# Dilated-window attention: the third pattern accumulated in PSUM on the second, reciprocals and quotients in quarters

### What is the reference?

```python
DILATED_PATTERNS = ((128, 1), (512, 4), (2048, 16))

def _dilated_attention(q, k, v):
    outs, lses = [], []
    for window, dilation in DILATED_PATTERNS:
        o, lse = _dilated_window_branch(q, k, v, window, dilation)   # 129 keys p + dilation*j, |j| <= 64
        outs.append(o)
        lses.append(lse)
    w = jax.nn.softmax(jnp.stack(lses, axis=0), axis=0)
    return jnp.einsum('pbsh,pbshd->bshd', w, jnp.stack(outs, axis=0))

    attn = _dilated_attention(q, k, v).reshape(B, S, A)
    attn = attn * jax.nn.silu(g_a.astype(jnp.float32))
```

### What does the change do?

The groups of a head become 8: four of dilation 1, and four, one for each residue r modulo 4, that hold two blocks of dilation 4 and then two of dilation 16 (residues r, r+4, r+8, r+12 modulo 16). All four blocks accumulate into the same pair of banks. Within residue r the token of dilation 16 with residue r+4k and index m stands in column 4m+k, so its products are written to every fourth column, and the product with ones is written through a rearranged view. VectorE then adds each of these four groups into `accN` and `accD`. Ln, Exp and the quotient are made on four pieces of 512 columns, one to a block of the next head, instead of on 2048 columns at once. The waits on counters follow.

```diff
-    groups = ([(1, [0], 4 * g) for g in range(4)] + [(4, [r], 0) for r in range(4)]
-              + [(16, list(range(4 * g, 4 * g + 4)), 0) for g in range(4)])
-    for g, (d, residues, j0) in enumerate(groups):
+    parts = ([(g, 1, [0], 4 * g) for g in range(4)]
+             + [(4 + r, d, [r] if d == 4 else [r, r + 4, r + 8, r + 12], 0) for r in range(4) for d in (4, 16)])
+    for g, d, residues, j0 in parts:
...
-            blocks.append(dict(group=g, d=d, r=residues[0], parity=parity, pieces=pieces,
-                               mask=128 * MASK_ROW.index(kinds)))
+            blocks.append(dict(group=g, d=d, r=residues[0], pieces=pieces, first=parity == 0 and d < 16,
+                               last=parity == 1 and d != 4, mask=128 * MASK_ROW.index(kinds)))
...
                     if hd >= 1:
-                        h.wait_ge(s_sc, N_BLOCKS * hd - 8)
+                        h.wait_ge(s_sc, N_BLOCKS * hd - 2)
                     h.tensor_copy(out=q4[:].rearrange("p (r m) -> p r m", r=4),
...
-            if b == 16:
+            if b == 10:
                 h.wait_ge(s_q16, hd + 1)
...
-            if not odd:
+            if block["first"]:
                 pe_wait_group(h, hd, block["group"])
             for k, p in enumerate(block["pieces"]):
                 cols = slice(p["c0"], p["c0"] + p["ncol"])
-                h.matmul(pnum[bank][:, cols], lhsT=Vd[hd % 2][:, p["v"], :], rhs=PT[n % NP][:, cols],
-                         start=not odd and k == 0, stop=odd and k == len(block["pieces"]) - 1)
-            h.matmul(pden[bank][:], lhsT=ones[:], rhs=PT[n % NP][:], start=not odd, stop=odd).then_inc(s_pv, 1)
+                out = num[:, k:512:4] if block["d"] == 16 else num[:, cols]
+                h.matmul(out, lhsT=Vd[hd % 2][:, p["v"], :], rhs=PT[n % NP][:, cols],
+                         start=block["first"] and k == 0, stop=block["last"] and k == len(block["pieces"]) - 1)
+            out = den[:].rearrange("p (m j) -> p j m", j=4) if block["d"] == 16 else den[:]
+            h.matmul(out, lhsT=ones[:], rhs=PT[n % NP][:], start=block["first"], stop=block["last"]).then_inc(s_pv, 1)
...
-                if n >= N_BLOCKS + 4 and (n - 4) % N_BLOCKS == 0:
-                    hd = (n - 4) // N_BLOCKS - 1
-                    h.wait_ge(s_aD, 8 * (hd + 1))
-                    h.activation(out=accD[hd % 2][:], in_=accD[hd % 2][:], func=AF.Ln).then_inc(s_lnD, 1)
-                    h.wait_ge(s_lnD, hd + 1)
-                    h.activation(out=accD[hd % 2][:], in_=accD[hd % 2][:], func=AF.Exp, scale=-1.0).then_inc(s_reD, 1)
+                if n >= N_BLOCKS + 4 and (n - 4) % N_BLOCKS < 4:
+                    hd, part = (n - 4) // N_BLOCKS - 1, (n - 4) % N_BLOCKS
+                    cols = slice(512 * part, 512 * part + 512)
+                    h.wait_ge(s_aD, 4 * (hd + 1))
+                    h.activation(out=accD[hd % 2][:, cols], in_=accD[hd % 2][:, cols], func=AF.Ln).then_inc(s_lnD, 1)
+                    h.wait_ge(s_lnD, 4 * hd + part + 1)
+                    h.activation(out=accD[hd % 2][:, cols], in_=accD[hd % 2][:, cols], func=AF.Exp,
+                                 scale=-1.0).then_inc(s_reD, 1)
...
-            if d == 4:
-                vN = aN[:].rearrange("p (m r) -> p r m", r=4)[:, r, :]
-                vD = aD[:].rearrange("p (m r) -> p r m", r=4)[:, r, :]
-                h.tensor_tensor(out=vN, in0=pnum[bank][:], in1=vN, op=ALU.add).then_inc(s_aN, 1)
-                h.tensor_tensor(out=vD, in0=pden[bank][:], in1=vD, op=ALU.add).then_inc(s_aD, 1)
-            else:
-                vN = aN[:].rearrange("p (m r) -> p r m", r=16)[:, r:r + 4, :]
-                vD = aD[:].rearrange("p (m r) -> p r m", r=16)[:, r:r + 4, :]
-                h.tensor_tensor(out=vN, in0=pnum[bank][:].rearrange("p (r m) -> p r m", r=4), in1=vN,
-                                op=ALU.add).then_inc(s_aN, 1)
-                h.tensor_tensor(out=vD, in0=pden[bank][:].rearrange("p (r m) -> p r m", r=4), in1=vD,
-                                op=ALU.add).then_inc(s_aD, 1)
+            vN, vD = aN[:, r:NT:4], aD[:, r:NT:4]
+            h.tensor_tensor(out=vN, in0=pnum[bank][:], in1=vN, op=ALU.add).then_inc(s_aN, 1)
+            h.tensor_tensor(out=vD, in0=pden[bank][:], in1=vD, op=ALU.add).then_inc(s_aD, 1)
...
-                    h.wait_ge(s_reD, hd + 1)
+                    h.wait_ge(s_reD, 4 * hd + part + 1)
                     h.wait_ge(s_aN, N_GROUPS * (hd + 1))
-                    h.tensor_tensor(out=accN[hd % 2][:], in0=accN[hd % 2][:], in1=accD[hd % 2][:],
+                    h.tensor_tensor(out=accN[hd % 2][:, cols], in0=accN[hd % 2][:, cols], in1=accD[hd % 2][:, cols],
                                     op=ALU.mult).then_inc(s_nD, 1)
```

More of the change, by code:

```diff
@@ L128 @@
 N_BLOCKS = 24
-N_GROUPS = 12
+N_GROUPS = 8
 MASK_ROW = "LLLLabRRRRLabababR"
@@ L652, in pool_program @@
                 if hd >= 1:
-                    h.wait_ge(s_nD, hd)
+                    h.wait_ge(s_nD, 4 * hd)
                     h.wait_ge(d_ga, 16 * hd)
@@ L817, in pe_wait_group @@
             else:
-                h.wait_ge(s_aD, 8 * b_hd + b_g - 4 + 1)
+                h.wait_ge(s_aD, 4 * b_hd + b_g - 4 + 1)
         def pe_values(h, hd, b):
@@ L822, in pe_values @@
             block = BLOCKS[b]
-            bank, odd = block["group"] % 2, block["parity"] == 1
+            bank = block["group"] % 2
+            num, den = pnum[bank], pden[bank]
             h.wait_ge(s_pt, n + 1)
@@ L854, in pe_program @@
             h.wait_ge(s_aN, 8 * N_GROUPS)
-            h.wait_ge(s_aD, 8 * 8)
+            h.wait_ge(s_aD, 8 * 4)
             for i, (col, step, tile, k_tiles) in enumerate(SLICES):
@@ L976, in act_program @@
                 act_vd(h, 0, g)
-            for n in range(8 * N_BLOCKS + 5):
+            for n in range(8 * N_BLOCKS + 8):
                 hd, b = n // N_BLOCKS, n % N_BLOCKS
@@ L988, in act_program @@
                     block = BLOCKS[b]
-                    if block["d"] == 1 and block["parity"] == 1:
+                    if block["d"] == 1 and block["last"]:
                         group = block["group"]
@@ L992, in act_program @@
                         if hd >= 2:
-                            h.wait_ge(s_nD, hd - 1)
+                            h.wait_ge(s_nD, 4 * (hd - 1))
                         h.copy(out=accD[hd % 2][:, 512 * group:512 * group + 512],
                                in_=pden[group % 2][:]).then_inc(s_aD0, 1)
-                if n >= N_BLOCKS + 4 and (n - 4) % N_BLOCKS == 0:
-                    hd = (n - 4) // N_BLOCKS - 1
-                    h.wait_ge(s_aD, 8 * (hd + 1))
-                    h.activation(out=accD[hd % 2][:], in_=accD[hd % 2][:], func=AF.Ln).then_inc(s_lnD, 1)
-                    h.wait_ge(s_lnD, hd + 1)
-                    h.activation(out=accD[hd % 2][:], in_=accD[hd % 2][:], func=AF.Exp, scale=-1.0).then_inc(s_reD, 1)
+                if n >= N_BLOCKS + 4 and (n - 4) % N_BLOCKS < 4:
[6 more added lines that the diff above has]
+                                 scale=-1.0).then_inc(s_reD, 1)
         def dve_x_pair(h, m):
@@ L1129, in dve_group @@
             if group > 4:
-                h.wait_ge(s_aD, 8 * hd + group - 4)
-            if d == 4:
-                vN = aN[:].rearrange("p (m r) -> p r m", r=4)[:, r, :]
-                vD = aD[:].rearrange("p (m r) -> p r m", r=4)[:, r, :]
-                h.tensor_tensor(out=vN, in0=pnum[bank][:], in1=vN, op=ALU.add).then_inc(s_aN, 1)
-                h.tensor_tensor(out=vD, in0=pden[bank][:], in1=vD, op=ALU.add).then_inc(s_aD, 1)
-            else:
-                vN = aN[:].rearrange("p (m r) -> p r m", r=16)[:, r:r + 4, :]
-                vD = aD[:].rearrange("p (m r) -> p r m", r=16)[:, r:r + 4, :]
-                h.tensor_tensor(out=vN, in0=pnum[bank][:].rearrange("p (r m) -> p r m", r=4), in1=vN,
-                                op=ALU.add).then_inc(s_aN, 1)
-                h.tensor_tensor(out=vD, in0=pden[bank][:].rearrange("p (r m) -> p r m", r=4), in1=vD,
-                                op=ALU.add).then_inc(s_aD, 1)
+                h.wait_ge(s_aD, 4 * hd + group - 4)
+            vN, vD = aN[:, r:NT:4], aD[:, r:NT:4]
+            h.tensor_tensor(out=vN, in0=pnum[bank][:], in1=vN, op=ALU.add).then_inc(s_aN, 1)
+            h.tensor_tensor(out=vD, in0=pden[bank][:], in1=vD, op=ALU.add).then_inc(s_aD, 1)
         def dve_program(h):
@@ L1149, in dve_program @@
                 dve_vd(h, 0, g)
-            for n in range(8 * N_BLOCKS + 6):
+            for n in range(8 * N_BLOCKS + 9):
                 hd, b = n // N_BLOCKS, n % N_BLOCKS
@@ L1153, in dve_program @@
                     dve_vd(h, hd + 1, VT_AFTER[b])
-                if 2 <= n < 8 * N_BLOCKS + 2 and BLOCKS[(n - 2) % N_BLOCKS]["parity"] == 1:
+                if 2 <= n < 8 * N_BLOCKS + 2 and BLOCKS[(n - 2) % N_BLOCKS]["last"]:
                     dve_group(h, (n - 2) // N_BLOCKS, (n - 2) % N_BLOCKS)
```

(9 more changed lines are left out.)

### Where does the old version spend its time?

How to read it: one execution, slowest core, us unless ns; L and a number is a source line. 1 busy time by engine, 2 the same in 40 slices (tenths; PEclk the granted TensorE clock), 3 DMA queues, 4 the chain that set the end, 5 groups by cost and what they waited for, 6 DMA issues and landing times.

```text
span 1696.2 us, 25293 instructions; the slowest of 8 cores (1666.8 to 1696.2 us)
## 1 busy us (share of the span) xinstructions
PE 1520.8 (90%) x8108; PEld 751.3 (44%) x8108; DVE 685.4 (40%) x856; ACT 555.3 (33%) x869; POOL 437.3 (26%) x321
## 2 busy tenths in 40 slices
PE   0899699699999999999999999698898469989999
PEld 0344244244444444444445454366566324434444
DVE  1766366420133330233019781078778513312111
ACT  2343344321344441344322223287777400000000
POOL 2233223200266660466204230123333200100000
PEclk9999899989999999999999999799999779999999
DMA  9667846824322227422624222422326095597564
GB/s 230 171 198 189 200 140 212 188 59 87 78 72 69 69 65 159 91 63 60 118 69 112 76 66 78 169 76 78 135 88 224 25 274 110 81 188 173 154 156 143
DMA packets 113820, 211.87 MB, mean 125 GB/s; under 512 B 10336, under 2 KB 77024, under 8 KB 101856
## 3 DMA queue, kind: packets, MB, share of 16 engines
q1 hardware_dynamic: 91536, 167.79, 31.5%
q0 software_dynamic: 22160, 42.47, 16.7%
HBM read 193.97 MB, written 58.72 MB: 149 GB/s over the span
## 4 chain that ended last, share of the span: by engine, by line
PE 70%; DMA 10%; DVE 9%; ACT 4%; issue 3%; POOL 2%; SPq 0%; DVEq 0%; ACTq 0%; POOLq 0%
PE ps_pacc L699 44%; PE ps_py L883 11%; PE ps_po L867 5%; DMA sb_xr<-x_own 3%; DMA VS<-sb_ot 2%; DVE sb_accN L1139 2%; DVE sb_sqb L1011 2%; DMA UOS<-sb_ot 2%; ACT sb_sqb L899 2%; DVE sb_accD L1141 2%; POOL sb_xacc L574 2%; PE ps_pvt L781 1%; PE ps_pnum L832 1%; DMA sb_ur<-US 1%; DMA sb_xq<-x_t 1%
## 5 line engine op out<-in xcount | busy, mean ns | idle before, releaser
L699 PE MATMUL ps_pacc<-sb_hTa,sb_wbf 128*128 128x512 bf16 x3072 | 685.5, 382 | 12.5 <-DVE sb_hTa L1022 6.8
L699 PEld LDWEIGHTS ps_pacc<-sb_hTa,sb_wbf 128*128 128x128 bf16 x3072 | 301.7, 98 | 385.8 <-issue 32.0
L699 PE MATMUL ps_pacc<-sb_hTb,sb_wbf 128*128 128x512 bf16 x1024 | 230.0, 385 | 3.6 <-ACT sb_ot L945 3.6
L883 PE MATMUL ps_py<-sb_wo,sb_mixT 128*128 128x512 bf16 x1024 | 224.6, 382 | 8.8 <-DVE sb_yo L1178 7.1
L883 PEld LDWEIGHTS ps_py<-sb_wo,sb_mixT 128*128 128x128 bf16 x1024 | 100.7, 99 | 132.7 <-issue 14.5
L699 PEld LDWEIGHTS ps_pacc<-sb_hTb,sb_wbf 128*128 128x128 bf16 x1024 | 101.2, 99 | 130.7 <-issue 14.2
L574 POOL TENSOR_TENSOR sb_xacc<-sb_xacc,sb_sqb 128x512 f32<-128x512 f32 x70 | 88.6, 1265 | 199.9 <-DVE sb_sqb L1011 199.8
L983 ACT ACTIVATE sb_PT<-ps_psc 128x512 bf16<-128x512 f32 x192 | 113.6, 602 | 57.3 <-PE ps_psc L803 56.9
L587 POOL TENSOR_TENSOR sb_ot<-sb_t 32x512 bf16<-32x512 f32 x80 | 100.5, 1256 | 116.8 <-DVE sb_t L1105 114.6
L1094 DVE SCALAR_TENSOR_TENSOR sb_ot<-ps_pacc,sb_kg_t,sb_rs 128x512 bf16<-128x512 f32 x48 | 36.0, 751 | 211.5 <-ACT sb_rs L961 211.5
L1178 DVE TENSOR_TENSOR sb_yo<-ps_py,sb_xr 128x512 f32<-128x512 f32 x64 | 44.2, 691 | 188.7 <-PE ps_py L883 100.7
(11 more groups left out here) (85 smaller groups left out, 1513.5 us busy)
## 6 DMA issues: line engine op xcount, KB each, us to landing
sb_xq<-x_t SPq DMA_DIRECT2D x40, 1024.0 KB, 10.5
sb_wbf<-w_in POOLq DMA_DIRECT2D x32, 1024.0 KB, 10.5
sb_xr<-x_own SPq DMA_DIRECT2D x64, 256.0 KB, 4.5
y<-sb_yo SPq DMA_DIRECT2D x64, 256.0 KB, 4.0
VS<-sb_ot SPq DMA_DIRECT2D x64, 128.0 KB, 5.0
KS<-sb_ot SPq DMA_DIRECT2D x64, 128.0 KB, 1.9
US<-sb_ug SPq DMA_DIRECT2D x64, 128.0 KB, 1.9
sb_vT<-VS SPq DMA_DIRECT2D x8, 1024.0 KB, 4.9
```

The lines of the kernel that those rows point to most:

```text
L699: m = h.matmul(pacc[a][:], lhsT=wbf[sl][:, c, 128 * it.sub:128 * it.sub + 128], rhs=src[:, c, :], start=c == 0, stop=c == 15)
L883: m = h.matmul(py[n % 4][:], lhsT=mixT[:, c, 128 * t:128 * t + 128], rhs=wt[:, c, l0:l0 + 512], start=c == 0, stop=c == 15)
```

### What were the times without the change?

| what | value |
|---|---|
| time, median of 3 runs (1692.73 to 1904.3) | 1697.88 us |
| the profiled execution: its time | 1697.71 us |
| its span on the slowest core (core 1; the others 1666.8 to 1690.6) | 1696.2 us |
| TensorE matmul busy | 1520.8 us (90%) |
| VectorE busy | 685.4 us (40%) |
| ScalarE busy | 555.3 us (33%) |
| GpSimd busy | 437.3 us (26%) |
| chain that ended last: TensorE / DMA / VectorE / ScalarE | 70% / 10% / 9% / 4% |
| of it VectorE into `accN` at L1139 / into `accD` at L1141 | 2% / 2% |
| attention's part of the span, about | 1087 to 1349 us |
| first `US` load after it, in the chain | 22.51 us from 1353.41 us |

### What was expected?

TensorE was taken to set attention's pace, with holes waiting for VectorE and for ScalarE's exponentials. Terms of -17, +4 and -2 us summed to -15 us: 1683 us, expected between 1667 and 1699 us.

### Faster or slower?

Slower: a run takes 0.79% more time than it did.

The changed kernel takes 1708.75 us (median of 5 runs) against 1697.19 us for the kernel before (5 runs). The ratio is 1.0079, with a 95% interval of 1.0052 to 1.0106: slower by 0.8%, small, but clear of the noise.

What follows compares the result with a forecast made beforehand.

Steps and rivals of the forecast that it cites:

- Products, columns and exponentials are as many as before.: In attention, the claim that the change leaves these counts the same; the sum gave it no term of its own.
- strongest counter-case: In dilation 16, writes to every fourth column take twice the time: +28 us over 64 blocks, ending at about 1711 us.
- The waits for VectorE: In attention, TensorE's value products wait for VectorE to empty a bank pair; with 64 adds removed, nearly all closes: -17 us.
- The quarters: Ln and Exp cut in four on ScalarE take 4.4 to 5 us against 3.9; 0.6 us for each of seven heads: +4 us.
- ScalarE would hold TensorE up as before: In attention, TensorE's mask products wait 20.2 us for exponentials, chiefly during the last head's Ln and Exp; these holes stay.
- The tail: After the last head, the last VectorE adds end earlier behind TensorE and the quarters overlap with the quotients: -2 us.

### Why was the prediction wrong?

The forecast was 1683 us, a gain of 15 us; the kernel lost 12. The main cause of the slowdown is that TensorE's products of dilation 16 write columns that are not neighbours, and take nearly twice the time for it. With those products written to neighbouring columns, and all else of the change kept (a kernel that serves to measure time only, since it adds the third pattern at the wrong tokens), it took 1685.52 us, 0.9907 of the kernel before, and attention 244.3 us instead of 271.3: the strided writes cost 27 us and turned a gain into a loss.

**The step that failed: "Products, columns and exponentials are as many as before."** For that reason the sum had no term for TensorE's own work. The count was right, the price was not. 512 columns cost 0.22 us when written side by side and 0.40 to 0.43 us when written four apart. No row of the kernel before shows a product written that way, and the sum silently took the old price for the new form. The forecast did name this as its strongest counter-case, at double time and 28 us, which would end at 1711 us. That size was right, and the kernel ended at 1708.75 us; but the term had no place in the sum, and 1711 us lies outside the range of 1667 to 1699 us.

In the Trainium skill, the page "Advanced Engine Details and Errata", section "PSUM Cachelines", says that PSUM works in lines of 8 bytes, two float32 values, and that any non-contiguous pattern significantly slows matmuls. This case's runs agree: two apart and four apart both took 0.43 us for 512 columns against 0.22 us, and 1.0080 and 1.0079 of the time before. The page gives no factor; here it is just under two. Its mechanism, the line of two values, is borne out only so far: pairs of neighbours with gaps between them weren't tried.

**The waits for VectorE: forecast -17 us, right in kind, a little large.** TensorE's value products were to wait no longer for VectorE's adds to empty a pair of banks. The weight loads of the value products stood still 4.0 us instead of 16.9, so 12.9 us went. One wait a head is left, since the first groups of a head still follow the last one's adds closely. The count behind it was right: the groups of dilation 4 and 16 now need 64 adds in all instead of 128. These are the groups of the kernel after from 1100 to 1350 us (busy us, mean ns, idle before):

```profile
L1141 DVE TENSOR_TENSOR sb_accN<-ps_pnum,sb_accN 128x512 f32<-128x512 f32 x31 | 34.9, 1127 | 81.8 <-PE ps_pden L840 81.8
...
L1142 DVE TENSOR_TENSOR sb_accD<-ps_pden,sb_accD 128x512 f32<-128x512 f32 x31 | 34.2, 1102 | 0.0
```

VectorE's idle time ahead of its adds is now 81.8 us in total, all of it waiting for TensorE: it no longer sets the pace.

**The quarters: forecast +4 us, not told apart from nothing.** Ln, Exp and the quotient on four pieces instead of whole rows were to give ScalarE 0.6 us more of work a head. They gave it 1.3 us: four pieces take 4 x (0.64 + 0.63) = 5.1 us, where the two whole activations took 1.92 + 1.91 = 3.8 us, so that work was sized at half.

```profile
L1007 ACT ACTIVATE sb_accD<-sb_accD 128x512 f32<-128x512 f32 x28 | 17.9, 640 | 0.0
L1009 ACT ACTIVATE sb_accD<-sb_accD 128x512 f32<-128x512 f32 x28 | 17.6, 630 | 2.6
```

That ScalarE would hold TensorE up as before was right: the mask products wait 21.8 us for the exponentials against 20.2, and their weight loads stand still 29.5 us against 22.1. Put back to whole rows, with the strided writes kept, the kernel took 1710.97 us, 1.0061 (1.0044 to 1.0079) of the kernel before, where with the quarters it took 1.0079 (1.0052 to 1.0106): what the quarters cost in time is not told apart from nothing. TensorE's clock, for which the forecast had no term, hides part of it: over the stage it fell to half 5 times on the eight cores with the change, and 28 times with whole rows put back.

**The tail: forecast -2 us, measured -0.8.** The work behind the last head was to get shorter. From the start of the last product with ones to the last gate product it was 10.0 us before (1338.76 to 1348.80 us) and 9.2 after (1351.50 to 1360.70 us), on the slowest core of each.

So the rest of the forecast stands as a total; its single terms are read from waits and timelines, and no run isolates the adds or the tail. With the strided writes taken out, attention falls from 258.0 to 244.3 us, 13.7 us, where the sum without them said 15, and the kernel takes 1685.52 us. The failure was one term of +27 us that was priced at zero.

### What carries over to other kernels?

When work moves to another engine, price the new form of its instructions, not only their number: here a matmul that wrote every second or fourth float32 column of PSUM paid almost double for each column. Weigh that against what it saves. Here 27 us on TensorE, the engine that sets the pace, bought about 14 us of gaps; where the same merge is wanted, an order of queries that lets both patterns write neighbouring columns would be needed, which was not tried. And a form of instruction that no row of the old trace shows belongs into the sum as its likeliest price, not into the sentence on risks.

### What did the runs show of the hardware?

- Columns written two apart cost TensorE the same as four apart: 0.43 us for 512 float32 columns with one weight tile, against 0.22 us for neighbours. All these products add to what the bank holds; a strided write that begins a sum was not tried. The matmul that follows, though it writes neighbours, starts its own successor after 0.26 us instead of 0.22.
- The value products, four of 128 columns with a weight load each, paid as much in all as the one product of 512 columns. Putting the product with ones alone back to neighbours took attention from 271.3 to 257.7 us, 13.6 us over 64 blocks, and putting the value products back too another 13.4 us, to 244.3. Here the cost follows the columns, not the instructions.
- A long hole can be paid twice. In the kernel with whole rows put back, after TensorE had stood idle for 2.11 us, the next 3.3 us ran at a granted clock of 0.51, the 1.2 GHz level, with starts 0.43 us apart instead of 0.22. The kernel before does the same: after 2.69 us without a matmul the rows from 1318.70 us on run at 0.50 for 2.4 us. The length of the hole alone doesn't settle it: on the same core with whole rows put back, after an equal hole the row at 1136.92 us lasts 0.38 us, its length at full clock.
- With the quarters the holes are more but shorter: 22 waits of the mask products for ScalarE with 2.0 us the longest, against 13 with 2.6 us the longest when whole rows are put back. From 1110 to 1320 us the granted clock is 0.96 to 0.99 on the cores before, 0.99 to 1.00 with the full change, 0.98 to 0.99 with the quarters and neighbouring columns, and 0.96 to 0.98 with whole rows put back. Read in steps of half a microsecond, it falls to half 23 times on the eight cores before, 5 times with the full change, 14 times with neighbouring columns, and 28 times with whole rows. By an estimate from these steps, at about 1.7 us lost each time, whole rows lose 5 us a core more than the full change. This is likely why the quarters' longer work on ScalarE didn't show in the time; no run isolates it.

```profile
1136.92 0.38 PE L801 MATMUL ps_psc<-sb_mk,sb_ident 128*128 128x512 bf16 x1 [2.11 <-ACT sb_PT L989]
...
1318.70:1321.10 2.40, 2.40 (x10) 1.23 (x11) 2.19 (x2) 1.81 (x4) 0.43 (x1) 0.50 0.00 0
```

The first row is of the kernel with whole rows put back (start us, us, idle before), the second of the kernel before: stretch, us, busy times by engine, granted clock, DMA share, GB/s.
